# Down product with chained accumulation, output product in column halves, and the weight subtractions moved between GpSimd and VectorE

**Profiler page.** The page is one execution under the profiler, slowest core; times in us unless marked ns, Lnnn a source line. Parts: engine busy times, 40 slices in busy tenths (PEclk is TensorE's granted clock), DMA queues, the critical chain, the costliest instruction groups (busy, mean ns, idle before and its releaser), DMA issues.

```text
span 1639.2 us, 26165 instructions
## 1 busy us (share of the span) xinstructions
PE 1510.7 (92%) x10807; PEld 1487.4 (91%) x10807; DVE 846.7 (52%) x957; ACT 543.8 (33%) x774; POOL 747.8 (46%) x483
## 2 busy tenths in 40 slices
PE   7999999999999998977999999999966888889997
PEld 7899998999999998967999999999966888879997
DVE  5995894243223311086444444444433886888344
ACT  6213112234233212144333333333322333335444
POOL 1211311122122134366666776677744789573141
PEclk9999999999999998988999999999987999999998
DMA  6722727322111153331222222222159455242312
GB/s 176 215 70 87 120 67 197 88 76 72 52 51 45 46 170 114 127 106 40 78 78 78 78 70 71 72 71 71 51 189 350 164 167 166 85 141 92 91 36 104
DMA packets 196571, 173.04 MB, mean 106 GB/s; under 512 B 22608, under 2 KB 161532, under 8 KB 196398
## 3 DMA queue, kind: packets, MB, share of 16 engines
q1 hardware_dynamic: 189810, 162.97, 32.9%
q10 hardware_dynamic: 6656, 8.57, 1.5%
HBM read 132.84 MB, written 37.59 MB: 104 GB/s over the span
## 4 chain that ended last, share of the span: by engine, by line
PE 68%; DVE 13%; issue 7%; DMA 4%; POOL 3%; ACT 3%; SPq 2%; ACTq 0%; DVEq 0%
PE PS L2095 27%; PE PS L2450 19%; PE PS L2474 6%; PE PS L2515 4%; PE PS L2328 2%; DVE AR L1936 2%; DMA RW<-in_w_down 2%; DVE TB L1714 2%; DVE TB L1712 2%; PE PS L2172 2%; POOL TS L906 2%; POOL WR L912 2%; DMA sscr<-S 1%; PE PS L2157 1%; DVE TC L1902 1%
## 5 line engine op out<-in xcount | busy, mean ns | idle before, releaser
L2450 PE MATMUL PS<-XCH,WR 128*128 128x258 f32 x2464 | 407.2, 286 | 27.6 <-issue 10.9
L2450 PEld LDWEIGHTS PS<-XCH,WR 128*128 128x128 f32 x2464 | 345.6, 192 | 32.4 <-issue 31.0
L819 POOL TENSOR_TENSOR WL<-WST,WH 128x1024 fp32r<-128x1024 f32 x64 | 155.5, 2431 | 476.0 <-ACT WH L934 476.0
L2474 PE MATMUL PS<-AR,WR 128*128 128x258 f32 x1848 | 241.6, 296 | 61.2 <-DVE XT L1947 33.2
L2474 PEld LDWEIGHTS PS<-AR,WR 128*128 128x128 f32 x1848 | 238.9, 203 | 63.8 <-issue 39.7
L2450 PE MATMUL PS<-XCL,WR 128*128 128x258 f32 x1232 | 252.0, 286 | 0.0
L934 ACT ACTIVATE WR<-TS 128x512 fp32r<-128x512 f32 x143 | 87.8, 629 | 354.6 <-PE PS L2450 119.8
L2450 PEld LDWEIGHTS PS<-XCL,WR 128*128 128x128 f32 x1232 | 193.4, 191 | 0.0
L934 ACT ACTIVATE WH<-WST 128x1024 fp32r<-128x1024 f32 x64 | 64.2, 1004 | 262.7 <-PE PS L2095 165.1
L2095 PE MATMUL PS<-XH,WH 128*128 128x344 f32 x672 | 143.9, 322 | 1.9 <-POOL WL L819 1.4
L2095 PE MATMUL PS<-XL,WH 128*128 128x344 f32 x672 | 142.6, 320 | 0.0
(11 more groups left out here) (348 smaller groups left out, 2506.1 us busy)
## 6 DMA issues: line engine op xcount, KB each, us to landing
RW<-in_w_down SPq DMA_DIRECT2D x132, 256.0 KB, 2.9
WU<-in_w_up SPq DMA_DIRECT2D x44, 512.0 KB, 4.9
WST<-in_w_in SPq DMA_DIRECT2D x32, 512.0 KB, 4.6
gscr<-TC SPq DMA_DIRECT2D x22, 516.0 KB, 3.4
GP<-gscr SPq DMA_DIRECT2D x44, 258.0 KB, 5.8
xscr<-XT SPq DMA_DIRECT2D x1, 4128.0 KB, 15.9
x2scr<-XT SPq DMA_DIRECT2D x8, 516.0 KB, 3.3
XT<-x2scr SPq DMA_DIRECT2D x1, 4128.0 KB, 16.5
```

What stands on the lines that cost most here:

```text
L819: nc.gpsimd.tensor_tensor(WL[:, w], WST[:, slot, 0:tiles * P], WH[:, w].bitcast(F32), ALU.subtract).then_inc(s_wl, 1)
L2450: last = mm(PS[:, b + c, 0:HN], WR[:, idx, lo, w], xx[:, k * HT + c * HN:k * HT + (c + 1) * HN], start=(first and k == 0 and r == 0), stop ...
L2474: last = mm(PS[:, DN_BANK[p] + c, 0:HN], WR[:, s % NW, lo, p * P:(p + 1) * P], AR[s % NA][:, xl, c * HN:(c + 1) * HN], start=(k == 0 and r ...
```

**Timings so far.**

| what | before |
|---|---|
| time, median of 3 runs | 1638.57 us (1637.49 to 1641.09) |
| the profiled execution: its time, its span | 1641.15 us, 1639.2 us |
| mean granted TensorE clock | 0.965 |
| busy: TensorE matmul, VectorE, ScalarE, GpSimd | 1510.7, 846.7, 543.8, 747.8 us |
| chain that ended last: TensorE, VectorE, issue, DMA | 68%, 13%, 7%, 4% |
| up product, first matmul to last | 719.8 to 1205.5 us |
| up product from 765 to 1205 us | 3530 matmuls, TensorE busy 431.82 of 440 us; GpSimd busy 300.71 us in 224 instructions |
| down product: VectorE lo halves of the activations, 55 of them | mean 1.50 us each |
| down product: GpSimd weight sums, and lo halves of those | mean 1.63 and 1.57 us each |
| last GpSimd instruction of the down product | 1489.37 to 1491.08 us |
| TensorE idle ahead of down matmuls | 61.2 us, of it 33.2 behind VectorE's additions to x, 17.1 behind the lo halves of the activations |

**Task.**

```python
x = x + (sigmoid(gate_a) * z_a + sigmoid(gate_s) * z_b) @ w_o          # w_o 1024 x 1024
up_a, up_b = split(rms_norm(x, norm_ffn) @ w_up, 2)                    # w_up 1024 x 5632
up_a = causal_dwconv(up_a, ffn_buf, ffn_conv_w, ffn_conv_b)            # 3 taps along time
x = x + (gelu(up_a) * up_b) @ w_down                                   # w_down 2816 x 1024
x = x + sigmoid(rms_norm(x, norm_ple) @ w_ple_gate) * (p @ w_ple)      # p: 256 wide
y = rms_norm(x, norm_final)
```

**Change tried.** The down product: its block products come in another order and with other sums, so that the result of one stays in the PSUM banks and the next is accumulated on it; only three of the seven begin with cleared banks. Each is then added by VectorE into one quarter of x only (28 additions in place of 44), in the four output tiles apart. The first two steps of a block product, and the last two, are run tile by tile. The weight sums of the down product (4 for each of 11 rows of tiles, in place of one at each step that needed one) are made by GpSimd during the up product, stored to memory and loaded like plain weights. The activation sums are made by VectorE in place, 11 each of four sums, 44 in all. VectorE also makes the lo halves of the down weights; GpSimd does nothing in the down product. The transfers of activations are fewer and larger.

The output product is made in two column halves of 516, 16 products of 48 matmuls in place of 8 of 72, and each weight tile is loaded and split twice. The squares are summed and x is scaled by halves, the first half during the second half's products. The lo halves of scaled x are all made by VectorE (GpSimd made 12 of the 28); GpSimd makes the lo halves of the up weights, as before. Column pairs in the banks are cut as 256 and 260 instead of 258 and 258, so that they lie without a gap.

```diff
 KH = DT // 2
 NW = 7
 UP_SLOT = (6, 4, 0, 2)
@@ -76,13 +78,15 @@
 ND = 7 * KD
 NU = 7 * FT
 NA = 4
-DN_BANK = (4, 2, 6, 0)
+DN_BANK = (4, 6, 0, 2)
+DN_FRESH = (0, 1, 5)
...
-DN_A = ((A11,), (A11, A12, 1), (A12, A22, -1), (A22,), (A11, A22, 1), (A21, A22, 1), (A21, A11, -1))
-DN_W = (((0, 1), (1, 1), -1), ((1, 1),), ((1, 0), (1, 1), 1), ((1, 0), (0, 0), -1),
-        ((0, 0), (1, 1), 1), ((0, 0),), ((0, 0), (0, 1), 1))
-DN_C = (((A12, 1), (A22, 1)), ((A11, -1), (A12, 1)), ((A11, 1),), ((A11, 1), (A21, 1)),
-        ((A11, 1), (A22, 1)), ((A21, 1), (A22, -1)), ((A22, 1),))
+X_HI = (X_A11, X_A12, X_S3, X_S2, X_S1, X_A22, X_S4)
+X_LO = (X_A11, X_A12, X_S3, X_S2, X_S1, X_A22, X_S4)
+D_P2, D_P1, D_P6, D_P7, D_P4, D_P5, D_P3 = range(7)
+T_1, T_3, T_4, T_2 = range(4)
+DN_A = (A12, A11, A11, None, A22, A21, A12)
+DN_C = (A11, A11, A12, A22, A21, A22, A12)
...
-                i, k = divmod(s, KD)
-                for b, (kh, nh) in enumerate(DN_W[i][:2]):
-                    sp.dma_start(RW[:, s % 4, b, :], wdn[:, k + kh * KD, 512 * nh:512 * (nh + 1)]).then_inc(s_wu[s % 4], 16)
-            def g_load(b, k0, k1, landed):
-                t0 = KD if b in (A12, A22) else 0
-                u = slice(HT, T) if b in (A21, A22) else slice(0, HT)
-                for k in range(k0, k1):
-                    sp.dma_start(GA[b][k], gscr[t0 + k, :, u]).then_inc(landed, 16)
+                    sp.wait_ge(s_wlu, NU + 2 * (q - 4) + 2)
+                for s in range(2 * q, min(2 * q + 2, ND)):
+                    i, k = divmod(s, KD)
+                    if i == D_P6 and k < 2:
+                        sp.wait_ge(s_tst, 16 * KD)
+                    src = {D_P2: wdn[:, k + KD, 0:512], D_P1: wdn[:, k, 0:512], D_P6: tscr[k, :, T_2, :], D_P7: tscr[k, :, T_3, :],
+                           D_P4: tscr[k, :, T_4, :], D_P5: tscr[k, :, T_1, :], D_P3: wdn[:, k + KD, 512:D]}[i]
+                    sp.dma_start(w_raw(s), src).then_inc(s_wu[q % 4], 16)
...
+            def x_load(b, count):
+                if count:
+                    sp.wait_ge(s_xr[0], 16 * (DT + count))
+                m, h = KH if b in (A12, A22) else 0, 1 if b in (A21, A22) else 0
+                dst = XT[:, m * T:(m + KH) * T].rearrange("p (m t) -> p m t", t=T)[:, :, h * HT:(h + 1) * HT]
+                sp.dma_start(dst, x2scr[m:m + KH, :, h * HT:(h + 1) * HT].rearrange("m p t -> p m t")).then_inc(s_xr[0], 16)
...
+            for n in range(NO):
+                if n + 1 < NO:
+                    lo(G_P5 + n + 1, (n + 1) % 2)
+                if n % DT < DT - 1:
+                    add_squares(n)
...
+            def t_sum(k, j):
+                tp = TP[k % 2]
+                pool.wait_ge(s_td[k % 2], 32 * (k // 2 + 1))
+                if j:
+                    pool.wait_ge(s_tp, 4 * k + j)
+                o, x, y = ((T_1, 1, 0), (T_3, 3, 1), (T_2, 3, T_1), (T_4, 2, T_2))[j]
+                nc.gpsimd.tensor_tensor(tp[:, o, :], tp[:, x, :], tp[:, y, :], ALU.subtract).then_inc(s_tp, 1)
+            pool.wait_ge(s_po, N_P5 + NO)
...
-            def dn_sum(s):
-                w = DN_W[s // KD]
-                if len(w) > 1:
-                    pool.wait_ge(s_wu[s % 4], raw_count(s))
-                    nc.gpsimd.tensor_tensor(TS[:, s % 4, :], RW[:, s % 4, 0, :], RW[:, s % 4, 1, :],
-                                            ALU.add if w[2] > 0 else ALU.subtract).then_inc(s_ts, 1)
...
-            def dn_lo(s):
-                pool.wait_ge(s_whu, NU + s + 1)
-                raw = TS[:, s % 4, :] if len(DN_W[s // KD]) > 1 else RW[:, s % 4, 0, :]
-                nc.gpsimd.tensor_tensor(WR[:, s % NW, 1, :], raw, WR[:, s % NW, 0, :].bitcast(F32), ALU.subtract).then_inc(s_wlu, 1)
-            dn_sum(0)
-            for s in range(ND):
-                if s + 1 < ND:
-                    dn_sum(s + 1)
-                dn_lo(s)
+                for j in (range(4) if f == FT - 1 else ((0, 1) if f % 2 else (2, 3))):
...
+            def roots_half(h):
+                c = 5 * h
+                dve.wait_ge(s_rt, h + 1)
+                nc.vector.reciprocal(SSQ[0:4, 1, c + 4:c + 5], SSQ[0:4, 0, c + 4:c + 5])
+                nc.vector.reciprocal(SSQ[:, 1, c:c + 4], SSQ[:, 0, c:c + 4]).then_inc(s_r7, 1)
+            def roots_spread(h):
+                dve.wait_ge(s_t7, h + 1)
+                nc.vector.tensor_copy(RS[:, h * HT:h * HT + 512], PS[:, 7, :])
+                nc.vector.tensor_copy(RS[:, h * HT + 512:(h + 1) * HT], PS[:, 6, 400:404]).then_inc(s_rc, 1)
+                dve.wait_ge(s_rc, h + 1)
+            def x_norm(m, h):
+                dve.wait_ge(s_x2[h], 16 * DT)
+                dve.wait_ge(s_sq, DT * h + m + 1)
+                stt(x_half(XT, m, h), x_half(XT, m, h), KV[:, K_FFN + m:K_FFN + m + 1], RS[:, h * HT:(h + 1) * HT],
+                    ALU.mult, ALU.mult).then_inc(s_nx, 1)
+            def x_lo(i, k):
+                dve.wait_ge(s_xch, KH * X_HI.index(i) + k + 1)
+                tt(xc(i, 1, k), x_raw(i, k), xc(i, 0, k).bitcast(F32), ALU.subtract).then_inc(s_xcd, 1)
+            for n in range(NO):
+                h, m = divmod(n, DT)
+                dve.wait_ge(s_xr[n % 2], 16 * (n // 2 + 1))
+                dve.wait_ge(s_po, N_P5 + n + 1)
+                tt(x_half(XT, m, h), pair(wo_bank(n)), xr(n), ALU.add).then_inc(s_ev, 1)
+                for k in {3: (0, 1), 4: (2, 3), 5: (4,)}.get(n, ()):
                     p_lo(k)
-            def token_roots_inverted(count):
-                dve.wait_ge(s_rt, count)
+                if n == 6:
+                    dve.wait_ge(s_pwh, 1)
+                    tt(PLW[:, :], DST[:, :, :].rearrange("p f n -> p (f n)"), PHW[:, :].bitcast(F32), ALU.subtract).then_inc(s_pwl, 1)
+                if n == DT + 1:
+                    roots_half(0)
+                if n == DT + 2:
...
-            def dn_sum(s):
-                if s >= ND:
-                    return
-                i, k = divmod(s, KD)
-                if len(DN_A[i]) > 1:
-                    if k == 0:
-                        for b in DN_A[i][:2]:
-                            if b != A11:
-                                dve.wait_ge(s_gb, 16 * KD * {A12: 1, A22: 2, A21: 3}[b])
-                    dve.wait_ge(s_xcd, 4 * KH + s - 1)
-                    tt(AT[:, s % 2, :], GA[DN_A[i][0]][k], GA[DN_A[i][1]][k],
-                       ALU.add if DN_A[i][2] > 0 else ALU.subtract).then_inc(s_sx, 1)
-            def dn_lo(s):
-                if s >= ND:
-                    return
-                i, k = divmod(s, KD)
+            def dn_wlo(s):
+                if s < ND:
+                    if s == 0:
+                        dve.wait_ge(s_wlu, NU)
+                    dve.wait_ge(s_whu, NU + s + 1)
+                    tt(WR[:, s % NW, 1, :], w_raw(s), WR[:, s % NW, 0, :].bitcast(F32), ALU.subtract).then_inc(s_wlu, 1)
+            def dn_alo(s):
                 dve.wait_ge(s_xch, 7 * KH + s + 1)
-                if len(DN_A[i]) > 1:
-                    dve.wait_ge(s_sx, 4 * KH + sums_two(DN_A, s + 1))
-                    raw = AT[:, s % 2, :]
-                else:
-                    raw = GA[DN_A[i][0]][k]
-                tt(AR[s % NA][:, 1, :], raw, AR[s % NA][:, 0, :].bitcast(F32), ALU.subtract).then_inc(s_xcd, 1)
-            def dn_evict(i):
-                for p in range(4):
-                    dve.wait_ge(s_dp, 4 * i + p + 1)
-                    if i == 0:
-                        dve.wait_ge(s_x2l, 16)
-                    else:
-                        dve.wait_ge(s_ud, 5 * FT + 4 * i)
-                    for b, sign in DN_C[i]:
-                        x = h2(dn_x(b, p))
-                        last = tt(x, x, dn_pair(p), ALU.add if sign > 0 else ALU.subtract)
-                    last.then_inc(s_ud, 1)
-            for m in range(KH):
-                x_norm(m)
+                tt(AR[s % NA][:, 1, :], dn_raw(s), AR[s % NA][:, 0, :].bitcast(F32), ALU.subtract).then_inc(s_xcd, 1)
+            def sum_s1(k):
+                if k == 0:
+                    dve.wait_ge(s_gb, 112)
+                tt(GA[A21][k], GA[A21][k], GA[A22][k], ALU.add).then_inc(s_sx, 1)
+            def sum_s2(k):
+                dve.wait_ge(s_sx, dn_s1(k))
+                dve.wait_ge(s_xcd, 7 * KH + D_P1 * KD + k + 1)
+                tt(GA[A11][k], GA[A21][k], GA[A11][k], ALU.subtract).then_inc(s_sx, 1)
+            def sum_s3(k):
+                dve.wait_ge(s_sx, dn_s2(k))
+                if k >= 4:
+                    dve.wait_ge(s_xcd, 7 * KH + D_P7 * KD + k - 3)
+                tt(AT[:, k % 4, :], GA[A22][k], GA[A11][k], ALU.subtract).then_inc(s_sx, 1)
+            def sum_s4(k):
+                dve.wait_ge(s_sx, dn_s2(k))
+                dve.wait_ge(s_xcd, 7 * KH + D_P2 * KD + k + 1)
+                tt(GA[A12][k], GA[A12][k], GA[A11][k], ALU.subtract).then_inc(s_sx, 1)
+            def dn_evict(i, p):
+                dve.wait_ge(s_dp, 4 * i + p + 1)
+                if p == 0:
```

(180 more changed lines are left out.)

440 lines of the change are left out of this document (217 added, 223 removed).

**Effect.** The edit saved 3.0% of the run time.

The changed kernel takes 1590.29 us, median of 4 runs (1587.44 to 1591.69), against 1638.12 us (1637.49 to 1641.09) before: a ratio of 0.9702, 95% interval 0.9684 to 0.972. That is 48 us faster, where 83 were forecast, and 12 us above the stated range. The profiled execution took 1590.03 us, its span is 1588.2 us. One number ahead needs mending: the kernel before makes 48 additions to x in the down product, not 44; the trace has 48.

A forecast was written before the change was run, and what follows sets the result against it. TensorE was taken to set the pace but to starve in the down product and at the up product's start. The sum was 1639 - 73 - 18 + 7 = 1555 us, range 1535 to 1578.

The forecast's parts named there:

- The forecast for this term: Down product: falls from 302 to about 229 us, minus 73, leaving 10 us for the start and brief stalls.
- VectorE's slowed subtractions: Down product: VectorE's 516-column instruction takes 0.69 us instead of 1.68 once GpSimd is out, so VectorE keeps up.
- the additions to x whose place was to hide them: Down product: tile-wise ends of block products hide the 28 additions to x.
- The start of the up product: Up product's start: 25 us were lost while VectorE was busy; half the scaling under the output product gives minus 18.
- The step that failed: Up product: GpSimd's two more sums per step, about 3 us, fit into its idle 6, so they add nothing.
- The mis-sized term: Output product in halves: plus 7 us, from 2 us of matmuls and 5 us of stalls.
- "2 us" of matmuls: Output product: 768 matmuls at 0.119 us instead of 576 at 0.155 cost 2 us.
- "5 us of stalls": Output product: weights split every 5.7 us, with squares and copies in the same queues, cost 5 us.

**Why the prediction was half right.**

**The main cause of the measured gain** is the down product: it takes 228.8 us instead of 302.7, 74 us less; the rest of the kernel gives back some 23 of them in the spans. TensorE no longer starves: its idle time in the product fell from 61.2 to 6.9 us, and its busy time from 241.6 to 221.9, since after waits it had run at the lower clock (granted clock 0.93 from 1260 to 1488 us before, 1.00 from 1274 to 1461 after); from 1274 to 1461 us it runs 1579 matmuls without a gap. The forecast for this term was 73. That it fits so well is partly luck: 9 of the 74 us come back as a longer last up step (below). From the start of the last up step to the end of the first down block product the kernel went from 92.0 to 71.0 us, and over the other six block products from 231.8 to 188.1: together 65 us.

**What starved it was only partly what the prediction named.** It named GpSimd, VectorE's slowed subtractions, and the additions to x whose place was to hide them. Taken alone out of the kernel before, the weight sums gave 20 us, the activation sums 17 (of these 55 the change leaves out only 11), the 20 second additions 3. One thing that the prediction did not see gave as much as the largest of them: ScalarE copied the weights of four steps ahead in front of the activations that were due, and waited there for the end of the block product; turned round, with nothing else changed, the old kernel took 1617.7 us instead of 1639.5. The changed kernel has the turned order. Conversely, GpSimd's whole load put back into the changed kernel cost 18 us, 12 of them in the last six block products, which took 200.5 us; 31 of the 44 us gained there thus stand with GpSimd's load in place. The additions put back to their old place cost 2 us, within the spread: running the ends of block products tile by tile, by which the prediction hid them, was not needed.

So no single load explains the 74 us. The three pieces that the change has in full (weight sums, second additions, ScalarE's order) gave 45 us one by one; whether they overlap was not tried, and the rest stays open. A part lies at the start: in the kernel before, GpSimd stood idle for 16.0 us in the first block product until weights had landed, and TensorE waited 11.0 us behind it; after the change there is no wait once the first matmul has begun. What the fuller blocks of activation transfers and the early weight loads bring there was not tried alone; the first block product, with the wait ahead of it, went from 70.9 to 40.7 us, of which the weight sums alone gave 7 and ScalarE's order 5.

**VectorE and GpSimd slow each other.** VectorE's sum of two SBUF operands of 516 columns took 1.4 to 1.8 us while GpSimd worked and 0.69 us when it stood still; its additions to x, with one operand in PSUM, took 0.68 to 0.69 us in either case. GpSimd's lo half of the weights took 1.64 to 1.75 us beside VectorE's sums and 1.27 at the least, in the kernel with its load put back. By the Trainium skill, SBUF — State Buffer, section Who interferes with whom, a VectorE instruction with two SBUF inputs contends with a GpSimd instruction that reads SBUF, and one with at most one SBUF input, outside its two-port modes, does not. The traces agree.

**The start of the up product** was forecast to gain 18 us by scaling half of x under the output product. Its first step went from 45.5 to 21.0 us and the w_ple product from 31.9 to 29.5: 27 us. The direction was right and the size too small: the step now runs at the old kernel's pace of 20.95 us. No run changed this alone.

**The step that failed: "GpSimd's two sums more per up step, about 3 us, fit into its idle 6."** The idle time was read as busy share: 300.7 busy of 440 us leaves 6.6 us of 20.95 a step. But some 3 of them are waits that GpSimd cannot fill: three times a step GpSimd has made a weight sum, ScalarE copies it, and GpSimd waits 0.80 us before it can subtract the copy. Only one gap of 3.40 us was free. The two sums take 3.5 us, and the copies and lo halves around them start later. The step grew from 20.95 to 22.0 us, 22 us over 20 steps, and GpSimd became the engine that set the up product's pace: it has 23% of the chain that ended last, where it had 3%. TensorE's own waits there are put down to ScalarE's copies, but ScalarE stood 185.5 us behind GpSimd's sums from 800 to 1200 us, before the change 82.1. With the sums left out and their transfers kept the kernel took 1569.1 us instead of 1590.3, and the step 20.9 us.

**A cost that the prediction did not have: the last up step, 30.3 us instead of 21.1.** VectorE now makes the lo halves of the first down weights in it, ahead of results of the up product. The weights landed late, VectorE and ScalarE stood idle for 6.3 and 9.7 us, and TensorE waited 5.1 us behind them. With these lo halves on GpSimd, and the rest of its load put back too, the step took 23.7 us; but the first down block product then ended no earlier, 70.9 us after the start of the step against 71.0.

**The mis-sized term: 7 us for the output product in halves, "2 us" of matmuls and "5 us of stalls".** It cost 22.8. Products of 5.9 us instead of 11.5 no longer hide what the longer ones did. A weight load of 0.5 MB behind 2 MB of p and w_ple made TensorE wait 7.3 us; with those loads moved behind it the kernel took 1583.0 us. Eight scalings of x in front of one result on VectorE made TensorE wait 4.9 us; spread, the wait fell to 0.5 and the stage by 3.7 us, the kernel by an unclear 2.3. After each such wait a product ran slower (8.7 and 7.4 us against 5.9). All idle time in the stage went from 7.4 to 23.0 us. The remainder is 7 us of busy time. Estimated from the lengths of the products, some 3 of them are the additional matmuls (16 of 5.9 us against 8 of 11.5) and some 3 the products slowed after waits (three of 7.4 to 8.7 us, against two of 13.2 before); the rest would be the square sums that now stand inside the stage. No run took these apart.

**The end** gave 4.2 us that were not forecast: GpSimd is idle at the end of the down product, and the wait for the gate product's first lo weights fell from 3.6 to 0.8 us. With GpSimd's load put back the end took 129.7 us instead of 126.8.

The sum is -74 -25 -2 +22 +9 +23 -4 = -51 us in the spans. Without the 22 us of the failed step and with the output product at its forecast 7 us it would have been -89, where -84 was forecast.

**What to carry to other kernels.**

Slack on an engine that hands work to and fro with another is not its idle share: find in its timeline the gap that remains when its waits for the other engine's answers are taken off, and compare that with what is to be added, at the speed it has beside its neighbours. In an in-order queue, put what is due next ahead of what prepares later steps (21.8 us in the kernel before), above all where the preparation waits for a buffer that the current stage frees last. Halving a product's length doubles the pace for everything that feeds it; look at what stands in the queues at that moment, one load of 2 MB or eight instructions in a row are enough to be seen. Compare stages by the same instructions before and after, and look at the stage ahead of the one that gained: 9 of the 74 us gained here had moved there.

**What was not expected of the hardware.**

- A wait of 3.9 us between block products cost more than itself: the 16 matmuls from 1433.69 us on took 0.233 us each instead of 0.119, at the lower clock level (granted clock 0.54 there).
- In the changed up product waits of up to 2.4 us at each step came with a mean granted clock of 0.96, where the denser old steps held 1.00; without the sums the clock from 770 to 1212 us was 0.99.
- GpSimd's subtraction of 128x512 took 1.27 us at the least and 2.23 at the most in the changed up product, 1.69 on the median.
